# Last block of an encoder kernel: order of steps, scaling of x on ScalarE, early products in the residual banks

**Profiler page.** The page is one execution under the profiler, slowest core; times in us unless marked ns, Lnnn a source line. Parts: engine busy times, 40 slices in busy tenths (PEclk is TensorE's granted clock), DMA queues, the critical chain, the costliest instruction groups (busy, mean ns, idle before and its releaser), DMA issues. The chain is left out here.

```text
span 2823.9 us, 44247 instructions; the slowest of 8 cores (2811.3 to 2823.9 us)
## 1 busy us (share of the span) xinstructions
PE 2516.5 (89%) x14880; PEld 1241.1 (44%) x14880; DVE 1406.8 (50%) x2469; ACT 1120.3 (40%) x1673; POOL 568.4 (20%) x1556
## 2 busy tenths in 40 slices
PE   3786599999999989679999889868999999999998
PEld 1343244344443434346666654434444444444443
DVE  4322146568676679545546753424443344334335
ACT  1423277667676732144448851122111211211122
POOL 1546675534434312100000000000000000000000
PEclk8898799999999989799999999989999999999999
DMA  9999656656554334530227644224755454646523
GB/s 214 139 176 207 123 126 131 115 101 104 108 96 87 59 53 70 115 75 1 31 75 166 158 124 87 31 30 67 93 80 80 70 81 69 89 65 84 76 45 134
DMA packets 191931, 270.82 MB, mean 96 GB/s; under 512 B 54112, under 2 KB 153696, under 8 KB 185056
## 3 DMA queue, kind: packets, MB, share of 16 engines
q0 software_dynamic: 86096, 145.07, 35.7%
q1 hardware_dynamic: 105616, 122.92, 16.7%
HBM read 374.69 MB, written 38.34 MB: 146 GB/s over the span
## 5 line engine op out<-in xcount | busy, mean ns | idle before, releaser
L1692 DVE TENSOR_TENSOR x<-pw,x 128x512 f32<-128x512 f32 x544 | 373.9, 691 | 609.2 <-PE pw L1765 508.4
L1079 PE MATMUL pm<-wk,QdT 128*128 128x512 bf16 x2048 | 483.5, 385 | 1.2 <-ACT regM L920 1.2
L1821 PE MATMUL pq<-OT,regM 128*128 128x512 bf16 x2048 | 448.5, 381 | 7.4 <-ACT regM L1665 5.2
L1765 PE MATMUL pw<-regM,QdT 128*128 128x512 bf16 x2048 | 444.5, 379 | 0.0
L1012 DVE TENSOR_SCALAR_CACHE_REDUCE OT<-OT,bis 128x2048 uint8<-128x2048 f32 (+3 forms) x216 | 391.2, 1811 | 22.7 <-DVE bis L1024 1.2
L1261 ACT ACTIVATE P<-pS 128x1024 bf16<-128x1024 f32 (+7 forms) x352 | 284.9, 830 | 171.5 <-PE pS L1401 147.3
L1671 ACT ACTIVATE pq<-pq 128x512 f32<-128x512 f32 x128 | 74.5, 582 | 684.0 <-PE pq L1821 684.0
L1821 PEld LDWEIGHTS pq<-OT,regM 128*128 128x128 bf16 x2048 | 200.9, 98 | 251.3 <-issue 13.2
L1765 PEld LDWEIGHTS pw<-regM,QdT 128*128 128x128 bf16 x2048 | 200.1, 98 | 241.9
L943 ACT ACTIVATE regM<-pz 128x1024 bf16<-128x1024 f32 x288 | 279.9, 1028 | 63.6 <-PE pz L1107 62.9
L1079 PEld LDWEIGHTS pm<-wk,QdT 128*128 128x128 bf16 x2048 | 200.2, 99 | 232.3 <-issue 13.5
(11 more groups left out here) (232 smaller groups left out, 2759.3 us busy)
## 6 DMA issues: line engine op xcount, KB each, us to landing
m<-x_all SPq DMA_DIRECT2D x64, 512.0 KB, 5.1
QdT<-xT POOLq DMA_DIRECT2D x64, 512.0 KB, 6.3
regM<-w_up POOLq DMA_DIRECT2D x16, 2048.0 KB, 22.7
regM<-w_down POOLq DMA_DIRECT2D x16, 2048.0 KB, 16.2
Vd_scr<-regM SPq DMA_DIRECT2D x16, 516.0 KB, 10.8
V<-Vd_scr SPq DMA_DIRECT2D x8, 1032.0 KB, 8.4
wk<-xq SPq DMA_DIRECT2D x8, 1024.0 KB, 26.7
wk<-wk_side POOLq DMA_DIRECT2D x2, 4096.0 KB, 58.7
```

What stands on the lines that cost most here:

```text
L1079: op = pe.matmul(pm[u % 2][:], lhsT=xB[t % 2][:, c, :], rhs=wk[:, c, 384 + 512 * i:896 + 512 * i], start=c == 0, stop=c == 15)
L1692: dve.tensor_tensor(out=xs_, in0=pw[k % 4][:], in1=xs_, op=ALU.add).then_inc(added.up(), 1)
L1765: op = pe.matmul(o_, lhsT=aT[ch % 2][:, fb, qs], rhs=wd[ch % 2][:, fb, g * 512:(g + 1) * 512], start=4 * i + fb == 0, stop=4 * i + fb == n ...
L1821: op = pe.matmul(pq[:, b * 512:b * 512 + 512], lhsT=wu[ch % 2][:, c, fb * 128:(fb + 1) * 128], rhs=hT[:, c, half * 512:half * 512 + 512], ...
```

**Starting point.**

| | before |
|---|---|
| median of 3 runs | 2835.49 us (2826.4 to 2836.07) |
| the profiled execution: its time, its span | 2826.61 us, 2823.9 us |
| TensorE busy (PE) | 2516.5 us, 89% |
| VectorE busy (DVE) | 1406.8 us, 50% |
| ScalarE busy (ACT) | 1120.3 us, 40% |
| GpSimd busy (POOL) | 568.4 us, 20% |
| up products, L1821 | 448.5 us busy, 7.4 us idle ahead |
| down products, L1765 | 444.5 us busy, 0.0 us idle ahead |
| output projection, L1753 | 120.5 us busy, 9.9 us idle ahead |

**Computes.**

```python
x = x + jnp.concatenate([a, bb], axis=-1) @ w_out[l]        # 2048 x 2048
hc = rmsnorm(x, g_cross[l])
mem_n = rmsnorm(mem, g_mem[l])
x = x + memory_cross_attention(hc, mem_n, w_q_cross[l], w_k_cross[l], w_v_cross[l], w_o_cross[l])
hm = rmsnorm(x, g_mlp[l])
x = x + jnp.square(jax.nn.relu(hm @ w_up[l])) @ w_down[l]   # 2048 -> 8192 -> 2048
return rmsnorm(x, g_final)
```

**Modification.** The list `order` is rewritten. The scaling of x is now a step of its own, X, done by ScalarE; step N keeps the squares, the variance and the root. The eight early up products (chunks 0 and 1, first half of the tokens) take their PSUM bank from the ring of four residual banks. The load of the second up weights is issued at step WO(1).

```diff
-            order = W(0) + W(1) + N(0, 0) + W(2) + T(0, 0) + N(0, 1) + W(3) + T(0, 1) + N(0, 2)
-            order += W(4, 0) + W(5, 0) + T(0, 2) + N(0, 3) + W(6, 0) + W(7, 0) + T(0, 3) + Q(0)
+            order = W(0) + W(1) + N(0, 0) + X(0, 0) + W(2) + T(0, 0) + N(0, 1) + X(0, 1) + W(3) + T(0, 1) + N(0, 2) + X(0, 2)
+            order += W(4, 0) + N(0, 3) + W(5, 0) + T(0, 2) + X(0, 3) + W(6, 0) + T(0, 3) + W(7, 0) + Q(0)
             for h in range(4):
-                order += SC(0, h) + W(4 + h, 1)
-            for s in range(4):
-                order += PV(s) + W(4 + s, 2) + TO(s)
-            order += WO(0) + W(4, 3) + N(1, 0) + N(0, 4) + WO(1) + W(5, 3) + T(1, 0) + T(0, 4) + N(1, 1) + N(0, 5)
-            order += WO(2) + W(6, 3) + T(1, 1) + T(0, 5) + N(1, 2) + N(0, 6) + WO(3) + W(7, 3) + T(1, 2) + T(0, 6) + N(1, 3) + N(0, 7)
-            order += T(1, 3) + T(0, 7) + Q(1)
+                order += W(4 + h, 1) + SC(0, h)
+            order += W(4, 2) + PV(0) + W(4, 3) + N(0, 4) + TO(0) + W(5, 2) + X(0, 4) + PV(1) + W(5, 3) + N(0, 5) + TO(1) + T(0, 4)
+            order += W(6, 2) + X(0, 5) + PV(2) + W(6, 3) + N(0, 6) + TO(2) + T(0, 5) + W(7, 2) + X(0, 6) + PV(3) + W(7, 3) + N(0, 7) + TO(3) + T(0, 6)
+            order += WO(0) + X(0, 7) + N(1, 0) + WO(1) + T(0, 7) + X(1, 0) + N(1, 1) + WO(2) + T(1, 0) + X(1, 1) + N(1, 2) + WO(3) + T(1, 1) + X(1, 2) + N(1, 3)
+            order += Q(1)[0:1] + T(1, 2) + X(1, 3) + Q(1)[1:2] + T(1, 3) + Q(1)[2:4]
             for h in range(4):
-                order += SC(1, h) + U(0, 0, h)
-            order += U(1, 0, 0) + PV(4) + U(1, 0, 1) + TO(4) + PV(5) + WO(4) + TO(5) + PV(6) + N(1, 4) + WO(5) + TO(6) + PV(7)
-            order += T(1, 4) + N(1, 5) + WO(6) + TO(7) + N(1, 6) + T(1, 5) + WO(7) + U(1, 0, 2) + T(1, 6) + N(1, 7) + U(1, 0, 3) + T(1, 7)
+                order += U(0, 0, h) + SC(1, h)
+            order += U(1, 0, 0) + PV(4) + U(1, 0, 1) + TO(4) + PV(5) + WO(4) + TO(5) + N(1, 4) + PV(6) + WO(5) + X(1, 4) + N(1, 5) + TO(6) + T(1, 4) + PV(7)
+            order += WO(6) + X(1, 5) + N(1, 6) + TO(7) + T(1, 5) + WO(7) + X(1, 6) + N(1, 7) + T(1, 6) + U(1, 0, 2) + X(1, 7) + T(1, 7) + U(1, 0, 3)
...
+            early = [("U", ch, 0, fb) for ch in range(2) for fb in range(4)]
+            ring = [step for step in order if step[0] in ("W", "WO", "D") or step in early]
+            place = {step: k for k, step in enumerate(ring)}
...
+            def bank(step):
+
+                return pw[place[step] % 4][:] if step in place else pq[:, qturn[step][1] * 512:qturn[step][1] * 512 + 512]
...
-                        elif step == ("Q", 1, 0):
+                        elif step == ("WO", 1, 0):
                             w.wait_ge(w_full, wdone("W", 7, 3))
                             up(1)
...
+                        elif kind == "X":
+                            k, s = step[1:]
+                            j = nb["N", k, s]
+                            w.wait_ge(x_rs, j + 1)
+                            act.activation(out=xb[j % 2][:], in_=x1[:, s, :], func=AF.Copy, scale=stx[:, k, s, 2:3]).then_inc(x_bf.up(), 1)
...
-                            w.wait_ge(x_rs, j + 1)
-                            if k < 2:
-                                dve.tensor_scalar(out=xb[nb[step] % 2][:], in0=x1[:, s, :], scalar1=stx[:, k, s, 2:3], scalar2=None, op0=ALU.mult).then_inc(x_bf.up(), 1)
-                            else:
+                            if k == 2:
+                                w.wait_ge(x_rs, j + 1)
```

More of the change, by code:

```diff
@@ L1503, in SC, with X @@
                 return [("S", half, h)]
-            order = W(0) + W(1) + N(0, 0) + W(2) + T(0, 0) + N(0, 1) + W(3) + T(0, 1) + N(0, 2)
-            order += W(4, 0) + W(5, 0) + T(0, 2) + N(0, 3) + W(6, 0) + W(7, 0) + T(0, 3) + Q(0)
+            def X(k, s):
+                return [("X", k, s)]
+            order = W(0) + W(1) + N(0, 0) + X(0, 0) + W(2) + T(0, 0) + N(0, 1) + X(0, 1) + W(3) + T(0, 1) + N(0, 2) + X(0, 2)
+            order += W(4, 0) + N(0, 3) + W(5, 0) + T(0, 2) + X(0, 3) + W(6, 0) + T(0, 3) + W(7, 0) + Q(0)
             for h in range(4):
-                order += SC(0, h) + W(4 + h, 1)
-            for s in range(4):
-                order += PV(s) + W(4 + s, 2) + TO(s)
-            order += WO(0) + W(4, 3) + N(1, 0) + N(0, 4) + WO(1) + W(5, 3) + T(1, 0) + T(0, 4) + N(1, 1) + N(0, 5)
-            order += WO(2) + W(6, 3) + T(1, 1) + T(0, 5) + N(1, 2) + N(0, 6) + WO(3) + W(7, 3) + T(1, 2) + T(0, 6) + N(1, 3) + N(0, 7)
-            order += T(1, 3) + T(0, 7) + Q(1)
+                order += W(4 + h, 1) + SC(0, h)
[3 more added lines that the diff above has]
+            order += Q(1)[0:1] + T(1, 2) + X(1, 3) + Q(1)[1:2] + T(1, 3) + Q(1)[2:4]
             for h in range(4):
-                order += SC(1, h) + U(0, 0, h)
-            order += U(1, 0, 0) + PV(4) + U(1, 0, 1) + TO(4) + PV(5) + WO(4) + TO(5) + PV(6) + N(1, 4) + WO(5) + TO(6) + PV(7)
-            order += T(1, 4) + N(1, 5) + WO(6) + TO(7) + N(1, 6) + T(1, 5) + WO(7) + U(1, 0, 2) + T(1, 6) + N(1, 7) + U(1, 0, 3) + T(1, 7)
+                order += U(0, 0, h) + SC(1, h)
+            order += U(1, 0, 0) + PV(4) + U(1, 0, 1) + TO(4) + PV(5) + WO(4) + TO(5) + N(1, 4) + PV(6) + WO(5) + X(1, 4) + N(1, 5) + TO(6) + T(1, 4) + PV(7)
+            order += WO(6) + X(1, 5) + N(1, 6) + TO(7) + T(1, 5) + WO(7) + X(1, 6) + N(1, 7) + T(1, 6) + U(1, 0, 2) + X(1, 7) + T(1, 7) + U(1, 0, 3)
             order += U(0, 1) + U(1, 1)
@@ L1537, in build_program @@
                     nt += 1
+                elif step in early:
+                    qturn[step] = (nq, None)
+                    nq += 1
                 elif step[0] in ("Q", "U"):
@@ L1667, in _ @@
                             ch, half, fb = step[1:]
-                            k, b = qturn[step]
-                            p_ = pq[:, b * 512:b * 512 + 512]
+                            k = qturn[step][0]
+                            p_ = bank(step)
                             w.wait_ge(q_full, k + 1)
@@ L1691, in _ @@
                             xs_ = x1[:, s, g * 512:(g + 1) * 512]
-                            dve.tensor_tensor(out=xs_, in0=pw[k % 4][:], in1=xs_, op=ALU.add).then_inc(added.up(), 1)
+                            dve.tensor_tensor(out=xs_, in0=bank(step), in1=xs_, op=ALU.add).then_inc(added.up(), 1)
                         elif kind == "N":
@@ L1741, in _, with free @@
                     w = Once(pe)
+                    def free(w, before):
+                        if before[0] == "U":
+                            w.wait_ge(q_ev, qturn[before][0] + 1)
+                        else:
+                            w.wait_ge(added, wturn[before] + 1)
                     for step in order:
@@ L1747, in _ @@
                             qs = slice(s * 128, (s + 1) * 128)
-                            if k >= 4:
-                                w.wait_ge(added, k - 3)
-                            o_ = pw[k % 4][:]
+                            if place[step] >= 4:
+                                free(w, ring[place[step] - 4])
+                            o_ = bank(step)
                             if kind == "W":
@@ L1815, in _ @@
                             ch, half, fb = step[1:]
-                            k, b = qturn[step]
-                            w.wait_ge(q_ev, qbefore[step])
+                            if step in place:
+                                free(w, ring[place[step] - 4])
+                            else:
+                                w.wait_ge(q_ev, qbefore[step])
                             w.wait_ge(u_in[ch % 2], 16 * (ch // 2 + 1))
@@ L1820, in _ @@
                             for c in range(16):
-                                op = pe.matmul(pq[:, b * 512:b * 512 + 512], lhsT=wu[ch % 2][:, c, fb * 128:(fb + 1) * 128], rhs=hT[:, c, half * 512:half * 512 + 512], start=c == 0, stop=c == 15)
+                                op = pe.matmul(bank(step), lhsT=wu[ch % 2][:, c, fb * 128:(fb + 1) * 128], rhs=hT[:, c, half * 512:half * 512 + 512], start=c == 0, stop=c == 15)
                             op.then_inc(q_full.up(), 1)
```

**Effect.** New time over old: 0.990, so faster.

The changed kernel took 2807.1 us (median; the kernel before 2836.07 us in the same set of executions). The ratio is 0.990, with a 95% interval of 0.988 to 0.9921: faster by 1.0%, 22 to 34 us.

The account below looks back on a forecast made before the run. TensorE bounds the last block, with about 56 us winnable at most. Of 46 us of idle 24 go, and of 10 us of clock perhaps 4 return: 28 us, giving 2808 us, range 2794 to 2823.

Parts of the forecast that it names:

- 46 us of idle: TensorE's idle in the last block: 38.9 us in four stretches plus an estimated 7 us ahead of them.
- some 10 us of lost clock: Last block: time lost to TensorE's lower granted clock, on top of idle; perhaps 4 us would return.
- The gains that the prediction named, 10 and 12 us: 10 us from ending the alternation on pq; 12 us from spreading WO, transposes and Q so evictions hide under products.
- Its two patterns: Last block's gaps: products wait for VectorE's adds (3.09 us idle); feed-forward products and scores alternating on pq wait for ScalarE (1.43 us).
- what stays: Idle expected to remain: variance waits about 9 us, WO and T rounds 5 us, second half about 8 us; 22 us.
- Scores and up products: With early U in the residual banks and a product ahead of each score, their waits for ScalarE vanish: 10 us.
- The transposes behind the variance: Where the variance awaiting the Square stands ahead of TO, transposes behind it wait nearly 3 us, three times, about 9 us.
- the four rounds of WO: Four WO and T rounds, some 5.5 us of VectorE against 4.4 us of TensorE, cost 5 us of remaining idle.
- the second half: The second half in the last block was to keep about 8 us of idle.
- VectorE's relief from scaling and from the wait for GpSimd: Scaling (1.28 us, sixteen times) and the GpSimd wait leave VectorE; ScalarE takes the pass and has the room.
- the first pattern: Products wait for adds emptying residual banks, VectorE being held by norms and scaling: 3.09 us idle, then 16 slow products.
- The way to slower: First down weights land late, TensorE waits 15 us, its clock falls, variance waits return: 2855 us; slower had chance 0.03.

**Why the prediction was right.**

**The main cause, with its numbers.** TensorE sets the time of the last block, and the change took out waits of TensorE between the first output projection product and the first down product: 45.8 us of waits became 22.5 us on one core, and this stretch fell from 308.6 us to 281.0 us (mean of 8 cores), 27.6 us, where the whole kernel fell by 1.0% of 2836 us, 28 us. Undoing parts shows whose work it was. The new order alone (with the new place of one weight load, which was not tried apart; no product waited for a load in either kernel) is worth 14.8 us. The early up products in the residual banks are worth another 11.9 us on top of it (293.8 us to 281.9 us), and 9.9 us in the old order by themselves. The move of the scaling to ScalarE is worth 0.9 us with both others in place (281.9 to 281.0 us), too little to tell from nothing in the times; alone, in the old order, it costs 5.8 us (308.6 to 314.4 us).

**The sum came out, its parts less so.** The prediction took 46 us of idle and some 10 us of lost clock as what could be won, let 24 us of idle and 4 us of clock go, and came to 28 us less, 2808 us. Measured were 23.3 us of idle (23.1 to 23.9 us over the eight cores), and, as the rest of the 27.6 us, 4.3 us of clock. The time was 2807.1 us. That it agrees within 1 us is partly luck. The gains that the prediction named, 10 and 12 us, add up to 22 and not to its 24 us. Its two patterns, products waiting for adds (8.8 us) and scores and up products waiting for ScalarE (11.4 us), held only 20.2 of the 45.8 us; the larger part were transposes, the products of the weighted values and those of the queries, waiting for VectorE's evictions and its scaling of x. And the net figure hides what moved: line by line 38.3 us of waits went and 15.0 us came, nearly all of it the transposes' waits for VectorE's copy of the transposed attention values (1.1 us before, 15.3 us now), which the prediction counted under what stays.

**Scores and up products: right, and slightly undersized.** The step was that scores and up products, alternating on the two PSUM banks pq, make each other wait for ScalarE, 10 us in all, and that other banks end it. The waits (9.7 us between the two, and 1.7 us for the evictions of Q) are all gone. With the early up products alone put back in pq the stretch took 13.9 us more: 11.3 us in eight waits, the rest at lower clock.

**The transposes behind the variance: right, shown, and counted too few.** The step was that VectorE still waits for the Square ahead of its variance, and that where this stands ahead of TO (the transposes of the cross attention's values) the transposes of the next tile wait nearly 3 us, three times. The timeline of the changed kernel (core 6) has the whole chain:

```profile
1797.46 0.69 DVE L1709 TENSOR_TENSOR x<-pw,x 128x512 f32<-128x512 f32 x1 [2.00 <-PE pw L1775]
1798.30 1.91 ACT L1663 ACTIVATE xb<-x 128x2048 bf16<-128x2048 f32 x1 [2.54 <-DVE x L1709]
1800.12 0.19 ACT L1663 ACTIVATION_READ_ACCUMULATOR xb<-x 128x1 f32 x1
1800.41 0.15 DVE L1714 TENSOR_SCALAR stx<-stx 128x1 f32<-128x1 f32 x1 [2.25 <-ACT xb L1663]
1800.51 0.42 DVE L1752 COPY regM<-pt 128x512 bf16<-128x512 bf16 x1
1801.08 0.61 PE L1798 MATMUL pt<-identb,xb 128*128 128x128 bf16 x8 [3.06 <-DVE regM L1752]
```

In brackets stand the idle time of the engine just before the instruction and what ended it. Read it from below. TensorE waits 3.06 us for a copy of 0.42 us. The copy's input was ready at about 1797.6 us, but ahead of it in VectorE's order stands the 0.15 us variance, idle for 2.25 us until ScalarE's Square has ended. The bracket at TensorE names the copy; the cause is two instructions further back and on another engine. There are five such waits, three in the first half of the tokens and two in the second. With five norm steps moved behind the transposes, and nothing else, they fell to 0.6 us each and the stretch by 19.3 us, to 261.7 us. The Trainium skill, Trainium Architecture — The Big Picture, in the section Inside one NeuronCore, says that each engine has its own instruction stream and that they meet only at semaphores; the trace agrees, with an engine that holds 0.42 us of ready work for 2.25 us because of the order it was given.

**Two terms were mis-sized, and cancelled.** The prediction gave the four rounds of WO (the cross attention's projection) and transposes 5 us of idle, at 5.5 us of VectorE against 4.4 us of TensorE each; they cost 0.8 us (0.27 and 0.53 us). VectorE's rounds took 5.0 to 5.3 us from variance to variance, not 5.5 us. That four residual banks absorb the rest of the deficit is likely, but no run isolates it. A slow start of TensorE (32 products in 8.76 us ahead of these rounds) is not the reason: with the norms behind the transposes it started at full clock (31 recorded products in 6.85 us), and the two waits were 0.27 and 0.52 us. It gave the second half about 8 us; that cost 12.5 us (0.45, 0.83, 0.80, 3.04, 0.77, 3.06 and 3.51 us). Two of these are the norm ahead of TO again, 6.1 us; it was named only with the first three. So 13.3 us stand against 13 us: that the two errors cancel is luck.

**One reason given was wrong.** The prediction let VectorE's relief from scaling and from the wait for GpSimd carry part of the first pattern, the waits for residual adds. That relief is worth 0.9 us in the new order; in the old order it makes the waits for the adds longer, 8.8 us to 10.8 us, since ScalarE then does Square, scaling, Square in one queue and VectorE waits 4.81 us for the last. What removed the waits for the adds is the order: with the new order alone, and VectorE scaling, they are gone too. With the early up products in pq, the relief even costs 1.1 us in the new order (293.8 to 294.9 us).

**The way to slower did not come, but its neighbour is near.** The late down weights were the rival, with 15 us of waiting. On core 6 they were asked for at 1922.8 us, landed in 23.7 us (median of the two chunks asked for together), and the first down product began at 1960.4 us without a wait. The tighter load is that of the first up weights: on core 6 asked for at 1828.0 us, landed 35.2 us later, first used at 1863.6 us, 0.5 us after landing; the other cores had 4 to 17 us in reserve. With five norms moved behind the transposes, core 0 waited 2.58 us for it.

**What to carry to other kernels.**

When a wait on the engine that sets the time is put down to a short copy on another engine, look at what stands ahead of that copy in its own order: a tiny instruction with a far-off dependency (here a 0.15 us variance behind a 1.9 us Square) holds all ready evictions behind it. Moving five such steps down the list gave 19.3 us, moving the scaling to another engine 0.9 us. Give two tenants of one pair of PSUM banks that alternate different banks before reordering anything; this gain was there in either order (9.9 us in the old, 11.9 us in the new). A wait costs more than its length when the clock drops behind it, as it did behind many waits of about 3 us and behind none of the five of 0.6 us, so remove the longer ones first.

**What the runs showed of the hardware.**

- **Short waits and the clock.** Behind a wait of 3.06 us in the changed kernel, 16 products of 128x512 took up to 5.30 us instead of 3.62 us, part of them at the lower of TensorE's two levels, 1.2 and 2.4 GHz: on core 6 the granted clock was 0.50 from 1801.9 to 1804.9 us, right behind the wait that ended at 1801.08 us. The granted clock of the windows with such waits was 0.89 and 0.86, that of the window without 1.00. Five waits of 0.6 us in the same places cost nothing measurable. But the length of a wait alone does not decide it. In the kernel before, the 16 products behind a wait of 3.09 or 3.10 us took 3.61 us in 8 of 16 cases over the eight cores, and 5.30 us or more in the other 8. In the changed kernel one of the waits of 3.06 us, on core 7, was followed by 16 products in 3.62 us. With the early up products put back in pq, waits of 1.3 and 1.5 us with 3.6 us of products between them cost clock in some rounds (6.53 and 5.01 us) and in others not (3.61 us, in the same run). The Trainium skill, TensorE: Matmul & The Clock Gate, Part 1, states that the gate knows these two levels only; the granted clocks of 0.50 and 1.00 agree. The same part of this page of the Trainium skill puts the loss to warming up at under 1% of a typical kernel's span. Here removing five waits gave back 8.0 us of clock, 3% of a stretch of 280 us, though 0.3% of the whole kernel.
- **The time of one load varies with the core.** The first 2048 KB load of up weights landed in 17.4 to 28.6 us on the eight cores of the kernel before, mean 22.2 us, and in 19.0 to 35.2 us, mean 27.0 us, in the changed kernel, where a second one followed 9.5 us behind it and took 23.7 to 36.7 us. The ranges overlap, and no run isolates what the second load costs the first.
- **Spread of the unchanged part.** All that precedes the last block is the same code in every kernel here, and yet it ended between 1662.0 and 1677.5 us (mean of 8 cores) in the profiled executions: a spread of more than half the effect. The stretch itself differed by at most 1.5 us between the cores of the changed kernel, by up to 7.5 us in the kernel before.
